# Expert kernel: the last quarters of gate and up in another order, indices taken earlier, the slot loop turned, and twelve unread products ahead of the later wide slots

**Profile.** The page is one execution under the profiler, slowest core; times in us unless marked ns, Lnnn a source line. Parts: engine busy times, 40 slices in busy tenths (PEclk is TensorE's granted clock), DMA queues, the critical chain, the costliest instruction groups (busy, mean ns, idle before and its releaser), DMA issues.

```text
span 1305.2 us, 16528 instructions
## 1 busy us (share of the span) xinstructions
PE 1224.0 (94%) x5885; PEld 849.5 (65%) x5885; DVE 734.5 (56%) x1072; ACT 670.9 (51%) x968; POOL 144.7 (11%) x228
## 2 busy tenths in 40 slices
PE   9989999999889998999899899989989988989996
PEld 7767888888666876843387673347875326768432
DVE  4866555556886888800288860048983017888001
ACT  5676544446895685710278550048763016867102
POOL 0400000000550693000000000000000000000000
PEclk9999999999999998999999899999989999989999
DMA  9805953412818798799999999999999999999996
GB/s 333 315 6 206 357 180 119 133 50 65 304 44 316 297 359 360 294 373 426 419 426 425 427 370 416 428 418 426 427 419 336 427 427 417 427 427 390 371 427 253
DMA packets 62358, 425.45 MB, mean 326 GB/s; under 512 B 4881, under 2 KB 12220, under 8 KB 37708
## 3 DMA queue, kind: packets, MB, share of 16 engines
q1 hardware_dynamic: 59744, 416.47, 79.0%
q0 software_dynamic: 2224, 6.85, 2.3%
q10 hardware_dynamic: 316, 1.07, 0.2%
HBM read 419.13 MB, written 5.24 MB: 325 GB/s over the span
## 4 chain that ended last, share of the span: by engine, by line
PE 52%; DMA 8%; issue 7%; DVE 3%; ACT 2%; POOL 0%; DVEq 0%; ACTq 0%; SPq 0%; POOLq 0%
PE bank L880 14%; PE bank L939 12%; PE bank L940 12%; PE bank L941 11%; DMA ring<-in_od_e_down_dram 7%; DVE flat L1929 1%; ACT w_hi L1321 1%; PE bank L831 1%; DVE w_lo L1896 1%; DMA flat<-in_od_router_dram 0%; DMA out_dram<-h,idx_t 0%; PE bank L797 0%; PE bank L789 0%; PE bank L1149 0%; PE bank L1158 0%
## 5 line engine op out<-in xcount | busy, mean ns | idle before, releaser
L1896 DVE TENSOR_TENSOR w_lo<-ring,w_hi 128x1024 fp32r<-128x1024 f32 x272 | 325.8, 1226 | 82.2 <-ACT w_hi L1321 71.8
L1321 ACT ACTIVATE w_hi<-ring 128x1024 fp32r<-128x1024 f32 x272 | 283.6, 1060 | 77.3 <-PE bank L941 65.0
L880 PE MATMUL bank<-ring,flat 128*64 128x512 f32 x1472 | 307.3, 570 | 15.9 <-DMA ring<-in_od_e_down_dram 13.1
L939 PE MATMUL bank<-w_hi,hT_hi 128*128 128x512 f32 (+3 forms) x728 | 281.8, 387 | 17.1 <-DVE w_lo L1896 10.2
L941 PE MATMUL bank<-w_lo,hT_hi 128*128 128x512 f32 (+3 forms) x728 | 278.0, 382 | 0.0
L940 PE MATMUL bank<-w_hi,hT_lo 128*128 128x512 f32 (+3 forms) x728 | 278.0, 382 | 0.0
L880 PEld LDWEIGHTS bank<-ring,flat 128*64 128x64 f32 x1472 | 99.3, 135 | 207.0 <-issue 163.8
L1998 DVE TENSOR_TENSOR w_lo<-ring,w_hi 128x1024 fp32r<-128x1024 f32 (+3 forms) x124 | 140.5, 1143 | 83.9 <-ACT w_hi L1418 83.7
L939 PEld LDWEIGHTS bank<-w_hi,hT_hi 128*128 128x128 f32 x728 | 138.0, 190 | 49.0 <-DVE w_lo L1896 19.4
L1418 ACT ACTIVATE w_hi<-ring 128x1024 fp32r<-128x1024 f32 (+3 forms) x124 | 121.0, 988 | 79.7 <-PE bank L941 79.5
L941 PEld LDWEIGHTS bank<-w_lo,hT_hi 128*128 128x128 f32 x728 | 138.0, 190 | 26.4
(11 more groups left out here) (363 smaller groups left out, 1102.4 us busy)
## 6 DMA issues: line engine op xcount, KB each, us to landing
ring<-in_od_e_gate_dram SPq DMA_DIRECT2D x64, 1792.0 KB, 15.5
ring<-in_od_e_up_dram SPq DMA_DIRECT2D x64, 1792.0 KB, 18.7
ring<-in_od_e_down_dram SPq DMA_DIRECT2D x64, 1792.0 KB, 23.3
ring<-in_ev_w_gate_dram SPq DMA_DIRECT2D x5, 2048.0 KB, 9.1
ring<-in_ev_w_up_dram SPq DMA_DIRECT2D x5, 2048.0 KB, 13.3
ring<-in_ev_w_down_dram SPq DMA_DIRECT2D x5, 2048.0 KB, 7.9
ring<-in_ev_w_in_dram SPq DMA_DIRECT2D x8, 512.0 KB, 9.0
ring<-in_ev_w_in_dram SPq DMA_DIRECT2D x2, 2048.0 KB, 15.5
```

The lines of the kernel that those rows point to most:

```text
L880: mm = pe.matmul(dst[g * CAP_N:(g + 1) * CAP_N, 0:n], left, rights[g], start=first, stop=final)
L939: pe.matmul(dst, hi, whi, start=first, stop=False)
L1321: act.activation(e_hi_at[place_of(q)], eights(e_quarter(q)), ACT.Copy).then_inc(hi_ready, 1)
L1896: dve.tensor_tensor(e_lo_at[place_of(q)], eights(e_quarter(q)), e_hi_at[place_of(q)].bitcast(F32), ALU.subtract).then_inc(lo_ready, 1)
```

**Old kernel.**

| | before |
|---|---|
| time, median of 3 runs | 1305.45 us (1301.01 to 1306.45) |
| the profiled execution: its time / its span | 1307.04 us / 1305.2 us |
| busy in the span: TensorE / VectorE / ScalarE | 94% / 56% / 51% |
| moved in all | 425.45 MB, mean 326 GB/s |
| ends of the four narrow slots (start of ScalarE's eviction; for the last, start of the last scatter) | 643.98, 862.76, 1080.86, 1297.78 us |
| second wide slot, gate to up: TensorE not in the chain of waits | 685.22 to 689.18 us |
| second wide slot, start: from the eviction to the first product | 643.98 to 647.32 us |
| rate of the transfers in 445 to 504.7 / 504.7 to 516 / 560.5 to 612 us | 370 / 358 / 400 GB/s |
| moved in 640 to 860 us (the windows' rates times their lengths) | 91.3 MB |
| one product behind the gap, chain of waits from 733.99 and from 743 us on | 0.43 us, 0.23 us |
| one scaling of an up bank by VectorE in the chain | 0.74 to 0.75 us |
| rate of the transfers in 612 to 640 and in 660 to 750 us | 427 GB/s |

**Reference program.**

```python
def moe_swiglu(h, router, e_gate, e_up, e_down):
    logits = (xt @ router).astype(jnp.float32)
    top_vals, top_idx = lax.top_k(logits, TOP_K)
    w = jax.nn.softmax(top_vals, axis=-1)
    gates = jnp.einsum("nk,nke->ne", w, jax.nn.one_hot(top_idx, N_EXPERTS, dtype=jnp.float32))
    for e in range(N_EXPERTS):
        out = out + gates[:, e:e + 1] * swiglu(xt, e_gate[e], e_up[e], e_down[e])
```

**Change tried.**

- The last seven quarters of gate and of up are taken in the order 0, 3, 4, 1, 5, 2, 6, so that the banks end at different positions; `last_use`, `piece_at` and `new_piece` follow the new order. Places of hi and lo go by position.
- VectorE scales an up bank, and turns the first group's rest, ahead of that position's split. TensorE's first turn stands ahead of the last up quarter instead of behind it.
- The indices of the narrow slot are prepared at position 14, placed at 18 and taken at 21 (before: 20, 24 and 26).
- The loop holds narrow then wide, with the first wide slot ahead of it and the last narrow slot behind it; the last narrow slot splits nothing more, and two small loads for that are gone. ScalarE does the first two splits of the next wide slot ahead of its last eviction.
- Every wide slot but the first begins with twelve 128x128 by 128x512 products into bank 7 that nobody reads.

```diff
+def quarter_order():
+    order = list(range(3 * E_KIND * E_UNITS // 2))
+    for first in (21, 49):
+        order[first:first + 7] = [first + i for i in (0, 3, 4, 1, 5, 2, 6)]
+    return order
+def units_at(n):
+    return [2 * E_ORDER[n] + m for m in range(2)]
+def piece_at(n):
+    return max(units_at(n)) // E_UNITS
+def last_use(i):
+    return max(n for n in range(len(E_ORDER)) for u in units_at(n) if u // E_UNITS == i)
+def ended_banks(kind, n):
+    i0 = 0 if kind == "gate" else E_KIND
+    uses = lambda b: [m for m in range(len(E_ORDER)) for u in units_at(m)
+                      if u % E_UNITS == b and i0 <= u // E_UNITS < i0 + E_KIND]
+    return [b for b in range(E_UNITS) if max(uses(b)) == n]
...
+        def upto(s, each, more):
+            loop, fixed = s
+            return each * fixed + more if loop is None else loop * each + (each * fixed + more)
...
             # SyncE, at its end
-            for i in range(2):
-                sp.wait_ge(n_used, last * E_PIECES + (E_PIECES - E_RING + i + 1))
-                sp.dma_start(e_ring(i)[:, 0:CAP_N], a["od_e_gate"][0, 0, 0:P, 0:CAP_N]).then_inc(e_arrived[i], 16)
...
             # TensorE
             def wide(s):
                 def turn(g):
-                    pe.wait_ge(e_hidden, s * E_UNITS + (4 if g == 0 else E_UNITS))
+                    pe.wait_ge(e_hidden, upto(s, E_UNITS, 4 if g < 3 else E_UNITS))
...
+                if s[0] is not None:
+                    for _ in range(12):
+                        pe.matmul(bank[7][:, :], aT_hi[:, 1, 0:P], aT_hi[:, 1:3, :].rearrange("p a n -> p (a n)"),
+                                  start=True, stop=True)
...
-                    if q == down0:
-                        pe.wait_ge(e_silu, s * E_UNITS + E_UNITS)
+                    if n == down0 - 1:
+                        pe.wait_ge(e_silu, upto(s, E_UNITS, E_UNITS))
                         turn(0)
...
-                    if q == 24:
-
-                        pe.wait_ge(slot_ready, s * 2 + 2)
+                    if n == 18:
+
+                        pe.wait_ge(slot_ready, upto(s, 2, 2))
                         place()
...
-            with pe.Fori(0, over + PAIRS) as s:
-                wide(s)
-                narrow(s)
+            last = over + (PAIRS - 1)
+            wide((None, 0))
+            with pe.Fori(0, last) as u:
+                narrow((u, 0))
+                wide((u, 1))
+            narrow((last, 0))
...
             # ScalarE
-                    if q == down0 - 1:
+                    if n == down0 - 2:
                         turned(0)
...
-                take_gathered(s * 4 + 5)
-                act.wait_ge(n_used, s * E_PIECES + E_PIECES)
...
+                take_gathered(upto(s, 4, 5))
+                if after:
+                    for n in range(2):
+                        split(after, n)
+                act.wait_ge(n_used, upto(s, E_PIECES, E_PIECES))
...
                 next_pair_taken(s, 1)
-                for q in range(AHEAD):
-                    split(s, 1, q)
+                if after:
+                    for n in range(2, AHEAD):
+                        split(after, n)
...
             # VectorE
-                for q in range(EQ):
-                    if q + AHEAD < EQ:
-                        split(s, 0, q + AHEAD)
-                    ended = ended_units("up", q)
+                for n in range(EQ):
+                    ended = ended_banks("up", n)
+                    if n + AHEAD < EQ and not ended:
+                        split(s, n + AHEAD)
...
+                    if n == down0 - 2:
+                        turned(0)
+                    if n + AHEAD < EQ and ended:
+                        split(s, n + AHEAD)
+                    if n == 14:
                         dve.wait_ge(sorted_ready, 1)
                         next_cur(s, 0)
...
-                    if q == 26:
+                    if n == 21:
                         placed_again(s, 0)
                         take_halves_placed()
-                    if q == down0 - 1:
-                        turned(0)
```

More of the change, by code:

```diff
@@ L208, in unit_of, with new_piece, ended_by @@
     return "down", k, d
[L211 to L229, removed]
+def quarter_order():
[3 more added lines that the diff above has]
+    return order
+E_ORDER = quarter_order()
+def units_at(n):
+    return [2 * E_ORDER[n] + m for m in range(2)]
+def piece_at(n):
+    return max(units_at(n)) // E_UNITS
+def new_piece(n):
+    return n == 0 or piece_at(n) > max(piece_at(m) for m in range(n))
+def last_use(i):
[5 more added lines that the diff above has]
+    return [b for b in range(E_UNITS) if max(uses(b)) == n]
+def ended_by(kind, n):
+    return sum(len(ended_banks(kind, m)) for m in range(n + 1))
 def place_of(q):
@@ L809, in out, with quarter @@
                 return bank[b][:, :].rearrange("p (a n) -> p a n", a=4)
[L811 to L816, removed]
+            def quarter(s, n):
+                pe.wait_ge(lo_ready, upto(s, EQ, NQ + n + 1))
+                for m, u in enumerate(units_at(n)):
+                    wh, wl = (at[place_of(n)][:, 4 * m:4 * m + 4, :] for at in (e_hi_at, e_lo_at))
+                    kind, k, b = unit_of(u)
                     if kind == "down":
@@ new lines, in wide @@
+                for n in range(EQ):
+                    if n in (0, 2):
+                        pe.wait_ge(e_lo, upto(s, 2, n // 2 + 1))
+                    if n == 3:
+                        pe.wait_ge(gate_taken, upto(s, 2, 1))
+                    if n == up0:
+                        pe.wait_ge(idx_ready, upto(s, 2, 2))
+                    if up0 <= n < up0 + 4:
+                        pe.wait_ge(e_silu, upto(s, E_UNITS, min(2 * (n - up0) + 1, E_UNITS - 1)))
+                    if n == down0 - 1:
+                        pe.wait_ge(e_silu, upto(s, E_UNITS, E_UNITS))
+                        turn(0)
+                    if n >= down0 and (n - down0) % 4 == 0:
+                        pe.wait_ge(e_aT_lo, upto(s, 7, (n - down0) // 4 + 1))
+                    quarter(s, n)
+                    if n >= down0 and (n - down0) % 4 == 1 and n + 4 < EQ:
+                        turn((n - down0) // 4 + 1)
+                    if n == 18:
+                        pe.wait_ge(slot_ready, upto(s, 2, 2))
@@ L860, in wide @@
                         place()
-                    if q == 72:
-                        pe.wait_ge(gathered, s * 32 + 16)
+                    if n == 72:
+                        pe.wait_ge(gathered, upto(s, 32, 16))
                         for b in range(4):
@@ L890, in narrow @@
                     if i == E_KIND:
-                        pe.wait_ge(y_ready, s * 2 + 1)
-                        pe.wait_ge(idx_ready, s * 2 + 3)
+                        pe.wait_ge(y_ready, upto(s, 2, 1))
+                        pe.wait_ge(idx_ready, upto(s, 2, 3))
                     w = e_ring(i).rearrange("p (m g) -> p g m", g=2)
@@ L1314, in experts_act, with split @@
             act.activation(cur_pair, next_pair, ACT.Copy).then_inc(gate_taken, 1)
[L1316 to L1321, removed]
+            def split(s, n):
+                i = piece_at(n)
+                if new_piece(n):
+                    act.wait_ge(e_arrived[i % E_RING], upto(s, 2 * TURNS, piece_arrived(i)))
+                act.wait_ge(quarter_used, upto(s, EQ, NQ + same_place_before(n) + 1))
+                act.activation(e_hi_at[place_of(n)], eights(e_quarter(n)), ACT.Copy).then_inc(hi_ready, 1)
             def next_pair_taken(s, slot):
-                act.wait_ge(y_ready, s * 2 + (slot + 1))
-                act.wait_ge(idx_ready, s * 2 + (slot + 2))
+                act.wait_ge(y_ready, upto(s, 2, slot + 1))
+                act.wait_ge(idx_ready, upto(s, 2, slot + 2))
                 act.activation(cur_pair, next_pair, ACT.Copy).then_inc(gate_taken, 1)
@@ L1335, in wide @@
                 down0 = E_KIND * E_UNITS
-                for q in range(EQ):
-                    if q + AHEAD < EQ:
-                        split(s, 0, q + AHEAD)
-                    ended = ended_units("gate", q)
+                for n in range(EQ):
+                    if n + AHEAD < EQ:
+                        split(s, n + AHEAD)
+                    ended = ended_banks("gate", n)
                     if ended:
-                        act.wait_ge(quarter_used, s * EQ + (NQ + q + 1))
+                        act.wait_ge(quarter_used, upto(s, EQ, NQ + n + 1))
                         act.wait_ge(x_stored, 16)
@@ L1345, in wide @@
                            .then_inc(e_silu, 1)
-                    if q == down0 - 1:
+                    if n == down0 - 2:
                         turned(0)
[L1348 to L1351, removed]
+                    if n >= down0 and (n - down0) % 4 == 1 and n + 4 < EQ:
+                        turned((n - down0) // 4 + 1)
+                    if n == 73:
+                        act.wait_ge(rows_turned, upto(s, 4, 4))
```

(100 more changed lines are left out.)

41 lines of the change are left out of this document (14 added, 27 removed).

**Predicted.** Narrow slots' weight waits and wide slots' delays to transfers alternately set the expert stage's pace. First pair 9 us plus later pairs 16 us gives 25, less 2 for loop code: 1305.4 - 23 = 1282 us, range 1270 to 1298.

**After the run.** The kernel now needs 1.3% less time.

The changed kernel takes 1286.11 us (median of 4 runs, 1284.5 to 1289.24) against 1303.23 us for the kernel before (4 runs, 1300.67 to 1306.45). The ratio is 0.987, with a 95% interval of 0.9837 to 0.9904: faster by 17 us. The profiled execution took 1289.24 us, its span is 1287.4 us.

What follows compares the result with a forecast made beforehand.

Steps and rivals of the forecast that it cites:

- The cap of the later pairs: Later pairs of wide and narrow slot: about 91.3 MB moved in 220 us, at least 214 us at 427 GB/s.
- 5 to 6 us each, three times, 16 us: Three later pairs: savings count only down to the transfers' 214 us, from 220 us, winning 16 us in all.
- The first pair's 9 us count whole: First wide and narrow slot: 27 us of transfer time lost there, so all 9 us saved in the wide slot count.
- The gap between up and down: Wide slot, between up and down: TensorE waits 11 us; finishing bank by bank leaves 4 us, saving 7 us.
- The idle 1.2 us at the first up quarter: Wide slot, gate to up: 4 us in the table, of which 1 to 2 us would be saved.
- the forecast for the wide slot (9 us): Saving inside a wide slot: 9 us in the first, 9 to 12 us in the others.
- a low-clock term: Wide slot, behind the up-to-down gap: eight half-clock products (0.43 instead of 0.23 us) save up to 1.5 us.
- The twelve products and the early splits: Start of later wide slots: splits remove most of 3.3 us; products cost 2.8 us, save some 1.6 us of half-clock work.
- The 2 us for a second copy of the loop's code: Whole kernel: 2 us taken off the 25 us gain for a second copy of the loop's code.
- The way to the slower side: Wide slots: eighth gate piece needed sooner, seventh freed later, VectorE limits, each slot 2 us longer: 1312 us; slower chance 0.05.

**Why the prediction was right, and where it was not.**

The forecast was 1282 us, 23 us below the kernel before; measured were 1286 us, 17 us below. The main cause of the outcome is that the change makes every wide slot some 7.5 us shorter for TensorE (the first one 121.0 instead of 128.6 us), and that the transfers of the weights cap what of this arrives at the end: with the loads of the narrow slots cut to half in both kernels and every instruction of the engines the same, the change is worth 34.5 us (1291.67 to 1257.21 us), with full loads 17 us.

- **The cap of the later pairs: right in kind, and its size met partly by luck.** The forecast took 91.3 MB a pair at 427 GB/s, that is 214 us, as the least that a later pair of a wide and a narrow slot can take. The changed kernel's three pairs took 214.3, 213.8 and 212.9 us, and four kernels with the new order (the changed one, the one without the twelve products, the new order alone, and the one with the loop as before) all lie between 212.9 and 214.5 us. But 91.3 MB was what moved in 220 us of the kernel before, longer than a pair, and no pair ran at 427 throughout: the changed kernel's first two such pairs moved 89.4 MB each at a mean of 417 to 419 GB/s, with the transfer engines busy all the time. Too many bytes at too high a rate gave the right time.
- **What the later pairs gain: over-sized, the last one most.** "5 to 6 us each, three times, 16 us" took all three to be as slow as the second or slower. Measured were 4.5, 4.3 and 2.8 us, 11.6 in all: the last pair took 215.8 us before already, only 3 us above the cap.
- **"The first pair's 9 us count whole": over-sized, and the other half of the miss.** The first wide slot became 7.6 us shorter and began 0.5 us earlier, so that the narrow slot behind it began 8.1 us earlier, but its end came only 5.4 us earlier. In the chain of waits TensorE's wait for down weights in that narrow slot grew from 28.19 to 30.86 us. In both kernels the transfers ran at 400 GB/s in the 51.5 us after the narrow slot's start and at 427 from then on, and the slot ended on them: in this execution time saved ahead of it was handed back in part. How much is handed back differs between executions: in the kernel without the twelve products, whose first pair does the same, the narrow slot began 7.3 us earlier than before and ended 7.6 us earlier. In the four kernels with the new order that slot ended 5.2 to 7.6 us earlier, in none 9. That the transfers had lost 27 us in that pair did not mean that each microsecond saved would give them one.
- **The gap between up and down: the mechanism right, its size misread.** The forecast said that TensorE waits 11 us there and saves 7. The chain of waits leaves TensorE for those 11 us, but TensorE had products left to do: the windows view shows it busy for 6.27 of 11.2 us. It was idle for 4.9 us, and the new order leaves 1.5 us: 3.4 saved, not 7. Putting only the quarters (with the first turn and VectorE's scalings) back in their old order brings the 4.9 us back and gives up about half of the whole gain.
- **What made up for it.** In the first wide slot no product runs at the lower clock any more; some eleven did before, 0.2 us each, 2.2 us, where the forecast had eight and up to 1.5 us. The idle 1.2 us at the first up quarter went through the earlier indices, as forecast (1 to 2 us). With 3.6 us of gap, which is what this slot saved there, that is 7.0 of the 7.6 us. So the forecast for the wide slot (9 us) came near in part because a low-clock term that was too small offset a gap term that was too large.
- **The twelve products and the early splits: harmless, and worth nothing here.** The forecast charged 2.8 us for the products and credited 1.6 us of clock and most of 3.3 us of start. Without the products the kernel took 1287.73 us instead of 1286.11, within the scatter of both. They fill a wait that stays 3.07 us long without them, because the first split of the wide slot now waits for the first gate piece (6.97 us of ScalarE's time ahead of the third wide slot), which lands after the last down piece; the early splits removed only 0.3 of the 3.39 us. The clock gain of 1.8 us is there in two of three wide slots, and the whole time does not show it.
- **The 2 us for a second copy of the loop's code: no run shows such a cost.** What was found are pauses of TensorE behind the loop's jump, 2.31 + 2.84 us in one narrow slot and 2.66 + 2.60 in the other. Moving them won nothing: with the loop as before (wide, then narrow) they left those places, pauses of 1.5 to 2 us stood ahead of the wide slots instead, and the kernel took 1289.0 us.
- **The way to the slower side did not come about.** The later release of the seventh gate piece and the earlier need of the eighth show nowhere: TensorE has no idle time above 0.25 us at the gate's last quarters in the changed kernel.

How the gain divides, each against the kernel before as timed beside it: the new order alone gave 1.2% (1289.23 us), everything but the order gave 0.65% (1295.95 us), both together 1.3% (1286.11 us). The order is the main part; the rest adds little to it, because it mostly buys time that the transfers have no use for.

Where the transfers stay below 427 GB/s in the first narrow slot can be read from the traces. It is the first ten microseconds: 298 GB/s in 560.5 to 570 us before, 288 in 552.5 to 562 us in the changed kernel, and 419 and more from then on. In those microseconds GpSimd's scatter of the wide slot's rows is under way; in 552 to 561 us its 102 packets, 0.42 MB, took 33% of the transfer engines' time, and the weights' 2.15 MB took 61%. That the scatter is what holds the weights up was not tried.

**What to carry to other kernels.**

Where two resources take turns as the limit, work out the floor of each for one round, and credit a saving only down to the higher floor; a cheap test of that is to halve the transfers and leave the arithmetic as it is. Read the idle time of an engine from its own timeline or from a window, not from the stretch in which the chain of waits runs through others: here that stretch was 11 us and the idle time 4.9. When several banks end together, a reordering that lets them end one by one adds no products; here it took most of the gap (4.9 to 1.5 us) and all of the low clock behind it away.

**What the runs showed of the hardware.**

The pause behind a loop's jump was long where the transfers were busy and short where they were not. In the changed kernel TensorE paused for 2.31 and 2.84 us in the first 8 us behind the jump, with the transfers at 426 GB/s ahead of it; with half loads, and 188 GB/s ahead of it, the same jump cost 0.21 us. In both cases the instruction queue moved two packets in the 9 us around it. The transfers' rate is not all of it: without the twelve products, also at 426 GB/s, the pauses were 2.24 and 1.08 us. The Trainium skill, page "Runtime: NRT & Kernel Launch", section "Instruction fetch mechanics", says that a taken branch whose target is outside the fetched window forces a fetch of the target before execution goes on. The traces agree: in the expert part these pauses stand behind the jump and nowhere else, in the narrow slots 2 and 3 and not in 1 and 4, and with the loop as before they moved with the jump to the wide slots. That the fetch is slow because it stands behind the weights' transfers fits the two numbers, but was only argued, not isolated.

Twelve unread products of 3.03 us in a wait of 3.07 us kept the granted clock at 1.00 in the 16 us behind, in all three wide slots; without them it was 0.89, 1.00 and 0.89. With the gap between up and down cut into idle pieces of 0.88, 0.36 and 0.22 us, the clock stayed at 1.00 without any filling; with pieces of 1.88 and 3.05 us it fell to products of 0.43 us.
